# One wait, one weight split and one group of matmuls moved around the layer norms of a four-layer model

**Profiler page.** How to read it: one execution, slowest core, us unless ns; L and a number is a source line. 1 busy time by engine, 2 the same in 40 slices (tenths; PEclk the granted TensorE clock), 3 DMA queues, 4 the chain that set the end, 5 groups by cost and what they waited for, 6 DMA issues and landing times.

```text
span 4002.5 us, 51437 instructions
## 1 busy us (share of the span) xinstructions
PE 3831.7 (96%) x20234; PEld 3224.8 (81%) x20234; DVE 2541.3 (63%) x4095; ACT 1385.2 (35%) x1994; POOL 566.5 (14%) x559
## 2 busy tenths in 40 slices
PE   8999999999999999999998989989999989999998
PEld 6888877888888888778887778878888877888886
DVE  4666676754674677778445489676665367866335
ACT  2222334322232224432132178431221235853223
POOL 1000402300120012130004200150000142113001
PEclk7999999999999999999999999989999999999999
DMA  4554212334333432125322011213322112322221
GB/s 183 194 210 163 85 64 74 137 143 172 137 148 136 176 108 75 43 95 191 135 79 86 11 28 31 80 54 126 126 106 107 57 48 63 71 77 85 95 95 63
DMA packets 71230, 415.97 MB, mean 104 GB/s; under 512 B 8928, under 2 KB 12129, under 8 KB 30049
## 3 DMA queue, kind: packets, MB, share of 16 engines
q1 hardware_dynamic: 69744, 406.63, 28.7%
q10 hardware_dynamic: 1264, 6.29, 0.4%
HBM read 391.92 MB, written 2.10 MB: 98 GB/s over the span
## 4 chain that ended last, share of the span: by engine, by line
PE 81%; DVE 14%; issue 2%; ACT 2%; POOL 2%; DMA 0%; DVEq 0%; ACTq 0%; POOLq 0%
PE ps L1934 25%; PE ps L1936 24%; PE ps L1935 24%; DVE nmax L3717 2%; PE ps L1928 1%; DVE w_lo L2751 1%; PE ps L2645 1%; POOL sq_h_lat L1056 1%; DVE gp_lo L3734 1%; DVE rstd_lat L3066 1%; DVE x_lat L3077 1%; DVE x_lat L3088 1%; DVE mp_lo L3734 1%; DVE gprob L3729 1%; DVE x_lat L3016 1%
## 5 line engine op out<-in xcount | busy, mean ns | idle before, releaser
L1934 PE MATMUL ps<-h_hi,w_lo 128*128 128x512 f32 (+2 forms) x2872 | 1096.2, 382 | 73.9 <-DVE h_lo L3096 51.9
L1936 PE MATMUL ps<-h_hi,w_hi 128*128 128x512 f32 (+2 forms) x2872 | 1073.3, 374 | 0.0
L1935 PE MATMUL ps<-h_lo,w_hi 128*128 128x512 f32 (+1 forms) x2800 | 1047.1, 374 | 0.0
L1262 ACT ACTIVATE w_hi<-raw 128x2048 fp32r<-128x2048 f32 (+3 forms) x262 | 457.8, 1748 | 1367.4 <-PE ps L1936 1329.4
L2751 DVE TENSOR_TENSOR w_lo<-raw,w_hi 128x2048 fp32r<-128x2048 f32 (+3 forms) x262 | 562.5, 2148 | 576.7 <-ACT w_hi L1262 576.4
L1934 PEld LDWEIGHTS ps<-h_hi,w_lo 128*128 128x128 f32 (+1 forms) x2872 | 548.4, 191 | 183.9 <-DVE h_lo L3096 42.2
L1936 PEld LDWEIGHTS ps<-h_hi,w_hi 128*128 128x128 f32 (+1 forms) x2872 | 548.3, 191 | 96.0
L1935 PEld LDWEIGHTS ps<-h_lo,w_hi 128*128 128x128 f32 x2800 | 535.1, 191 | 87.3 <-issue 0.5
L2837 DVE SCALAR_TENSOR_TENSOR ada_acc<-raw,c_act,ada_acc 128x256 f32<-128x256 f32 x1141 | 499.9, 483 | 16.8
L1934 PE MATMUL ps<-hid_hi,w_lo 128*128 128x512 f32 (+1 forms) x1272 | 499.6, 393 | 8.6 <-DVE w_lo L2751 6.7
L1936 PE MATMUL ps<-hid_hi,w_hi 128*128 128x512 f32 (+1 forms) x1272 | 490.4, 386 | 0.0
(11 more groups left out here) (486 smaller groups left out, 5968.5 us busy)
## 6 DMA issues: line engine op xcount, KB each, us to landing
raw<-ada SPq DMA_DIRECT2D x114, 1024.0 KB, 4.8
raw<-ffn_in SPq DMA_DIRECT2D x87, 1024.0 KB, 6.7
raw<-mlp_in SPq DMA_DIRECT2D x32, 1024.0 KB, 4.9
raw<-mlp_out SPq DMA_DIRECT2D x32, 1024.0 KB, 4.9
raw<-ffn_out SPq DMA_DIRECT2D x32, 768.0 KB, 5.1
raw<-ffn_out SPq DMA_DIRECT2D x32, 640.0 KB, 3.9
raw<-mix_p SPq DMA_DIRECT2D x14, 1024.0 KB, 4.8
raw<-mix_x SPq DMA_DIRECT2D x8, 1024.0 KB, 4.9
```

The costliest lines, as they stand in the source:

```text
L1262: eng.activation(w_hi[:, slot, 0:ln.width], raw[:, slot, 0:ln.width], ACT.Copy).then_inc(s_whi, 1)
L1934: eng.matmul(out, lo_w, hi_x, start=first, stop=False, skip_group_check=True)
L1935: eng.matmul(out, hi_w, lo_x, start=False, stop=False, skip_group_check=True)
L1936: return eng.matmul(out, hi_w, hi_x, start=False, stop=last, skip_group_check=True)
```

**Timings so far.**

| what | value |
|---|---|
| median of three executions | 4008.88 us |
| the profiled execution's time, its span | 4004.3 us, 4002.5 us |
| TensorE busy | 3831.7 us (96%) |
| VectorE busy | 2541.3 us (63%) |
| ScalarE busy, GpSimd busy | 1385.2 us (35%), 566.5 us (14%) |
| mean granted TensorE clock | 0.979 |
| chain that ended last, by engine | PE 81%, DVE 14%, issue 2%, ACT 2%, POOL 2% |

**Task.**

```python
# first block, twice: three sub-layers, each ending in a layer norm of 512 tokens x 1024
h = modulate(x, shift, scale)
x = layer_norm(ALPHA * x + gate * swiglu_ffn(h, w_in, w_out), g, b)      # FF = 2816
x = layer_norm(ALPHA * x + gate * mixer(modulate(x, ...)), g, b)
x = layer_norm(ALPHA * x + gate * swiglu_ffn(modulate(x, ...)), g, b)
# second block, two layers over the latent stream x (512 tokens) and a context xc (256 tokens)
h_lat = x * (1 + sc_a) + sh_a;  h_ctx = xc * (1 + csc_a) + csh_a
y_lat, y_ctx = mixer(h_lat, h_ctx)              # attention; keys of both streams
x  = layer_norm_2(alpha * x  + g_a * y_lat, ...)
x  = layer_norm_2(alpha * x  + g_m * relu(h @ w1) ** 2 @ w2, ...)
xc = the same with its own gates, in the first layer only
# ada: shift, scale and gate of each sub-layer are silu(c) @ w_ada + b_ada
```

**Modification.**

`linear` on VectorE gets a parameter that lowers the count for which `x_ready` waits, and the walk sets it for a linear of the latents that stands directly behind the context's reading. `ahead(norm.next, 0, 1)`, the split of the next linear's first unit, leaves `linear_then_norm` ahead of the last unit's tiles and goes into `apply` behind `last_tile(ln, 0)`. In TensorE's `after_norm`, `totals_begun(norm, 2)` goes from behind the fourth chunk of the second part to the head of that part.

```diff
@@ TensorE, after_norm
                     for n, p in enumerate(parts):
                         if p in norm.parts and len(ln.streams) > 1:
                             eng.wait_ge(s_evac, last_evac(norm, len(norm.parts) - 1 if before_it else norm.parts.index(p)))
+                        if p in norm.parts and closing[:1] == [2]:
+                            totals_begun(norm, 2)
                         for k in range(DC):
...
                             if p in norm.parts and k == 3 and closing:
-                                j = closing.pop(0)
-                                if j == 2:
-                                    totals_begun(norm, j)
-                                close(norm, j)
+                                close(norm, closing.pop(0))
@@ VectorE
-            def x_ready():
+            def x_ready(parts_behind=0):
 
                 if w.parts:
-                    eng.wait_ge(s_xa, DC * w.parts)
+                    eng.wait_ge(s_xa, DC * (w.parts - parts_behind))
...
-            def linear(ln, following):
+            def linear(ln, following, parts_behind=0):
                 lag = min(2, ln.n)
                 eng.wait_ge(s_evac, ln.e0)
                 if ln.evac == "resid":
-                    x_ready()
+                    x_ready(parts_behind)
@@ VectorE, apply
                 parts = norm.parts
                 last_tile(ln, 0)
+                if norm.next:
+                    ahead(norm.next, 0, 1)
                 deviation(norm, 0)
@@ VectorE, linear_then_norm
                 for m in range((ln.n - 2) * ln.tpu, (ln.n - 1) * ln.tpu):
                     tile(m)
-                if norm.next:
-                    ahead(norm.next, 0, 1)
                 for m in range((ln.n - 1) * ln.tpu, DC - 1):
                     tile(m)
@@ VectorE, the walk
                     elif not item[1].name.startswith("mix_") and item[1] not in CUSTOM:
-                        linear(item[1], following_of(j))
+                        lat_only = item[1].streams == ("lat",)
+                        linear(item[1], following_of(j), int(lat_only and sched[j - 1][0] == "ctx_in"))
```

**Outcome.** About level: a run takes 0.37% less time than it did.

The changed kernel takes 3989.61 us (median of 7 executions, 3984.77 to 3998.86). The kernel before, now with 7 executions, takes 4006.34 us (3999.92 to 4009.14). The ratio is 0.9963, with a 95% interval of 0.9953 to 0.9974: some 15 us less (10 to 19 us by the interval), where the sum of the forecast was 9.7 us.

A forecast was written before the change was run, and what follows sets the result against it. TensorE is busy for 96% of the span, so only its waits can be won. Waits for x_sum 7.5 us, less 0.8 us overhang, plus 3 us for the totals give 9.7 us: 3999.5 us, range 3995.0 to 4004.5 us.

The forecast's parts named there:

- The parameter of `x_ready` does nothing: VectorE's linear behind the context's reading: runs in linear_then_norm, which calls x_ready() without parts_behind, so the 5.71 us wait stays.
- The split's move ends the waits for `x_sum`: Five norms behind linears with two tiles a unit: TensorE's 8.0 us of waits for x_sum go, net 7.5 us.
- 6.7 us net: Split's move over all nine norms: 7.5 us won in five norms, less 0.8 us lost in four.
- 0.1 us at each of the five norms: Before the mean: the 2.29 us split nearly fits VectorE's 2.46 us pause, about 0.1 us given back each time.
- 0.2 us for each of the four norms: Norms behind one-tile-a-unit linears: the split overhangs the 1.90 us pause, about 0.2 us lost each, together 0.8 us.
- The way to slower: A 3.38 us split overhangs nine pauses, 10.8 us against 8.0 us; totals give nothing: about 4012 us; slower chance 0.03.
- The totals of the context at the head of part two, 3 us: Three ones-matmuls leave the stretch between context's last tile and mean: about 3 us over both norms of both streams.
- a forecast of 2 us: First norm of both streams: moving the ones-matmuls wins some 2 us, where VectorE paused 3.24 us for them.
- the forecast 1 us: Second norm of both streams: moving the ones-matmuls wins at most VectorE's pause of 1.10 us.
- 0.8 us for each of the three pairs of matmuls with ones: Between context's last tile and mean: one ones-matmul costs about 0.8 us, 1.6 us for two.
- 7.5 - 0.8 + 3 = 9.7 us: Whole kernel: x_sum waits won, less the four norms' overhang, plus the context's totals; close to 0.2% of the whole.
- The range of 9.5 us: Whole kernel's predicted time: 3995.0 to 4004.5 us, around 3999.5 us.

**Why the prediction missed the size.**

**The parameter of `x_ready` does nothing: right.** The prediction read from the line number of the waiting instruction that the linear behind the context's reading runs in `linear_then_norm`, which still calls `x_ready()` bare. VectorE's wait there is 5.71 us before and 5.72 us after, and the change without the parameter has the same instructions on every engine. Lifting that wait where the program really makes it brought about 9 us (ratio 0.9977, 0.9968 to 0.9985).

**The split's move ends the waits for `x_sum`: right, and the main cause of the gain.** The split is VectorE's forming of the next weights' remainder. The 8.0 us that TensorE waited before its sums over the channels are 0.0 us after. With this move alone the ratio was 0.9979 (0.9969 to 0.9988), 8 us of the whole change's 15 us. The prediction said 6.7 us net, in two steps. It gave back 0.1 us at each of the five norms behind linears with two tiles a unit, for a split that nearly fits into the pause before the mean. Nothing was given back: from the start of the last tile's first piece to the mean it is 2.60 us after and 2.94 us before. And it took 0.2 us for each of the four norms behind linears with one tile a unit, where the split overhangs. There the same distance is 2.60 us after and 2.37 us before, and from the evacuation of tile 6 to the mean it is 6.67 us after and 6.51 us before, a loss of 0.16 us. The way to slower, a split of 3.38 us in its new place too, did not come true: it takes 2.28 us there.

**The totals of the context at the head of part two, 3 us: right in sign, unequal in its terms.** In the first norm of both streams the context's mean comes 1.8 us earlier behind the last tile (5.81 to 4.03 us), for a forecast of 2 us. In the second the forecast 1 us did not show: 3.66 us before, 4.02 us after, because TensorE was at its lower level there in the traces with the move (granted clock 0.50) and at the higher in the trace before (1.00). In a kernel with the totals in their old place whose second norm also lies at the lower level it is 5.98 us, so at that level the move is worth 2 us there too. The prediction's 0.8 us for each of the three pairs of matmuls with ones was an average over both levels: they start 0.85 us apart in the first norm at the lower level and 0.43 us apart in the second at the higher. The move alone gave 0.9985 (0.9976 to 0.9994).

**The step that failed is the sum, "7.5 - 0.8 + 3 = 9.7 us", and the base under it.** The sum took TensorE's idle time for the whole gain and its clock as given, a term put at nothing without a reason. The idle time did fall as summed, from 170.8 to 160.8 us, and to 160.3 us in the profile of the same instructions built once more. But the time fell by 15 us (10 to 19 us) and, over all executions, by 13.3 us in the mean. That the clock's term is not nothing is shown by other edits. Lifting the wait of 5.93 us left a granted clock of 1.00 behind it, where it had been 0.53 for 3.5 us, and took 9 us off the kernel at 5.7 us less idle time. Prolonging the waits by one more VectorE operation of 2.28 us ahead of each split raised the idle time by 6.9 us, and the time by 17 us (12 to 23 us), at a granted clock of 0.9756 against 0.9784. In one norm's chain of the kernel before, a stretch at 1.2 GHz, about 1 us behind a wait of 2.15 us for `x_sum`, added 1.2 us (4.10 us to the mean instead of 2.95 us), and the changed kernel has none there. That the clock is also what this change gained beyond its idle time is not shown: in the profiled pair the busy time is the same (3831.7 and 3831.8 us), since the changed kernel has slow stretches at places where the kernel before has none. The base was 4008.88 us, a median of three; 29 later executions of the same kernel have a mean of 4005.8 us, so some 3 us of the distance between the forecast and the median were in the base. The page "TensorE: Matmul & The Clock Gate" of the Trainium skill says, in "What's actually happening", that idleness throttles the array and activity releases it; this case agrees, with 0.53 for 3.5 us behind a wait of 5.93 us and 1.00 at the same work where that wait was taken away.

**The range of 9.5 us was too narrow, and the first median was in part low by luck.** Seven executions of the changed kernel span 14 us, and they go by the clock: a mean of 3985.1 us at a granted clock of 0.981, 3988.8 us at 0.980, 3998.8 us at 0.977. The kernel before has 4000.7, 4002.1 and 4008.4 us at the same clocks, so like against like the change is worth 10 to 16 us. The first median, 3989.61 us, came from executions of which four had 0.980 or more. The same instructions measured again gave 3994.53 us, 0.5 us below the edge of the range. The same page of the Trainium skill, in the same section, calls the number of slow matmuls at a kernel's start "run-variable"; here, over the whole kernel, the mean granted clock of the changed instructions went from 0.976 to 0.981 between executions.

**What stays open.** All executions of the changed instructions (13) lie 13.3 us below those of the kernel before (29) in the mean. Of that 10 us are the idle time. What the other 3 us are is not settled: the two mean granted clocks are 0.9787 and 0.9785, so the share of time at the lower level is the same, and the difference of the means is uncertain by about 2 us. Whether the slow stretches lie at places that cost less after the change was not followed through more than one execution of each.

**What to carry to other kernels.**

Before pricing a lifted wait, look at which function the waiting line belongs to. Here one look at a line number showed that the edit stood in a function that this linear never runs through, and kept a gain of 6 us out of the forecast. Work that nobody needs soon belongs into the pause of its engine, behind the operation for which the bottleneck engine stands still. If a change is a few tenths of a per cent, compare span, idle time and busy time of the bottleneck engine separately, take the base from more than three executions, and give the range at least the spread that executions of one kernel show.

**What the runs showed of the hardware.**

Equal instructions had busy times of TensorE of 3831.8 and 3835.5 us, and the profiled kernels with the same matmuls, the one with the extra operations left out, ranged from 3825.2 to 3835.5 us. They go by the mean granted clock: 3825.2, 3825.5 and 3826.9 us at 0.980 and 0.981, 3831.7 us at 0.979, 3831.8 and 3835.5 us at 0.978.

Where another engine sets the pace, the lower level turns idle time into busy time and costs nothing: in the same 12 us behind the context's mean TensorE was busy for 8.30 us at a granted clock of 0.74 and for 6.94 us at 1.00, with VectorE's 18 operations taking 10.85 and 10.84 us. Where TensorE sets the pace it costs time: the mean of a norm's second 256 tokens came 2.49 us behind its piece at 1.00 and 4.03 us at 0.50.

The split and GpSimd's adding of squares were both slower side by side. Together at 702.43 us in the trace before, the split took 3.38 us and two additions of GpSimd 5.00 us. In the changed kernel the split starts behind them, and they took 2.28 us and 3.08 us. VectorE's maximum over the same weights took 2.27 us beside GpSimd's additions, which took 3.08 us there too.
